# Expert rows by indirect DMA through DRAM in place of one-hot matmuls

## What was changed

What it does:

- In the loop over the first seven experts the gathers, scatters, `selT` and `sel` are gone. The normalized rows are written to DRAM (`h2_rows`) by POOL. DVE works out for each token its slot in each of its two experts (`places`), POOL scatters the token numbers to a table in DRAM (`tok_tab`, four indirect DMAs), loads it back as `tok_of`, and fetches the 128 rows of the next expert with one indirect DMA into `grow`. PE transposes `grow` ahead of tile 32 (8 transposes); ACT copies `gT_hi` after its tile 35, and DVE now takes `gT_lo` as the difference, after its tile 36. At chunk 3 PE waits for that.
- The expert's output is copied to `yrow` by ACT after tile 3, and POOL writes it to DRAM (`y_rows`). Nothing is added to x in the loop.
- The eighth expert is written out behind the loop (`body(..., last=True)`). It keeps `sel`, `selT` and the scatter for its own output. While it runs, POOL fetches the two expert rows of each token (four indirect DMAs of 512 KB), and DVE adds them to x with the weights `pairw` after tiles 26, 30, 34 and 42.
- The first gather, for expert 0, stays as it was, and so does the second sweep (now `overflow`). POOL makes two token-number columns `tok_i` at the program's start.

The core of the diff:

```diff
+            for t in range(TT):
+                pool.iota(tok_i[:, t:t + 1], pattern=[[0, 1]], base=P * t, channel_multiplier=1).then_inc(s["ids"], 1)
...
+            for t in range(TT):
+                pool.wait_ge(s["norm_h"], TT * 3 + t + 1)
+                pool.dma_start(h2_rows[t * P:(t + 1) * P, :], hbuf[:, t, :]).then_inc(s_h2, 16)
...
+            pool.wait_ge(s["slots_ready"], 1)
+            for k in range(TOP_K):
+                for t in range(TT):
+                    pool.indirect_dma_start(tok_tab[:, :], bass.IndirectOffsetOnAxis(ap=slot_of[:, k, t:t + 1], axis=0),
+                                            tok_i[:, t:t + 1], None).then_inc(s_slot, 16)
...
+            def fetch(e):
+                if e > 1:
+                    pool.wait_ge(s["gat_done"], e + 1)
+                pool.indirect_dma_start(grow[:, :], None, h2_rows[:, :],
+                                        bass.IndirectOffsetOnAxis(ap=tok_of[:, e:e + 1], axis=0)).then_inc(s_grow, 16)
+
+            fetch(1)
+            for e in range(NE - 1):
+                if e + 2 < NE:
+                    fetch(e + 2)
+                pool.wait_ge(s["ey"], e + 2)
+                pool.dma_start(y_rows[e * P:(e + 1) * P, :], yrow[:, :]).then_inc(s_yrow, 16)
+                pool.wait_ge(s_yrow, 16 * (e + 1))
+                pool.memset(singles[:, 4:5], 0.0).then_inc(s["yrow_free"], 1)
+            pool.wait_ge(s["rows_ready"], 2)
+            for k in range(TOP_K):
+                for t in range(TT):
+                    pool.indirect_dma_start(pair[k][:, t, :], None, y_rows[:, :],
+                                            bass.IndirectOffsetOnAxis(ap=yrow_of[:, k, t:t + 1], axis=0)
+                                            ).then_inc(s_pair, 16)
...
@@ block.vector @@
+                    def body(base, e, last):
+                        for j in range(N_EXP):
+                            split(At(base + j, e, N_EXP), EXP_COLS[j])
...
+                            if j == 36 and not last:
+                                dve.wait_ge(s["gat_hi"], At(2, e, 1).count())
+                                tt(gT_lo[:, :, :], two(6).rearrange("p (k n) -> p k n", k=KC),
+                                   gT_hi[:, :, :].bitcast(F32), ALU.subtract).then_inc(s["gat_lo"], 1)
+                            if last and j in (26, 30, 34, 42):
+                                u = (26, 30, 34, 42).index(j)
+                                k, t = u // TT, u % TT
+                                if u == 0:
+                                    dve.wait_ge(s["x_new"], 3 * TT)
+                                    dve.wait_ge(s["rows_ready"], 2)
+                                    dve.wait_ge(s_pair, 16 * TOP_K * TT)
+                                elif k:
+                                    dve.wait_ge(s["y_summed"], t + 1)
+                                stt(x[:, t, :], pair[k][:, t, :], pairw[:, k, t:t + 1], x[:, t, :], ALU.mult, ALU.add
+                                    ).then_inc(s["y_summed"], 1)
...
@@ block.tensor @@
                         pe.wait_ge(s["hT_lo"], halves(1))
-                            gather(0, e, 0)
+                        if not last:
+                            pe.wait_ge(s_grow, At(16, e, 16).count())
+                            transposes(two(6), grow[:, :], KC).then_inc(s["gat_done"], 1)
+                        pe.wait_ge(s["ey"], At(n + 1, e, 1).count())
                         for k in range(EC):
                             if k == 3:
+                                if not last:
+                                    pe.wait_ge(s["gat_lo"], At(2, e, 1).count())
                                 pe.wait_ge(s["h3_used"], halves(2))
                                 transposes(two(6), ehid[:, HC:FE], EC // 2).then_inc(s["hT_done"], 1)
...
+                        with pe.Fori(0, NE - 1) as e:
+                            body(base, e, False)
+                        body(base + (NE - 1) * N_EXP, None, True)
+                        pe.wait_ge(s["ey_lo"], 1)
+                        scatter(0, s["sct_done"])
+                        scatter(1, s["sct_done"], 0)
```

More of the change, by code:

```diff
@@ L173, in program @@
         mhalf = singles[:, 8:16]
+        tok_i = singles[:, 2:2 + TT].bitcast(I32)
         ss = sb("ss", [P, TT])
@@ new lines, in experts @@
+                    def experts(base):
+                        for k in range(2):
+                            act.wait_ge(s["gat_done"], k + 1)
+                            a((gT_hi, gT_lo)[k][:, :, :], two(6).rearrange("p (k n) -> p k n", k=KC), ACT.Copy
+                              ).then_inc(s[("gat_hi", "gat_lo")[k]], 1)
+                        with act.Fori(0, NE - 1) as e:
+                            body(base, e, False)
+                        body(base + (NE - 1) * N_EXP, None, True)
+                        act.wait_ge(w_used, base + NE * N_EXP)
+                        a(y_hi[:, :], two(4), ACT.Copy).then_inc(s["ey_hi"], 1)
@@ new lines, in experts @@
+                    def experts(base):
+                        select(slice(0, 1), 0, s["sel_ready"])
+                        weights()
+                        places()
+                        with dve.Fori(0, NE - 1) as e:
+                            body(base, e, False)
+                        body(base + (NE - 1) * N_EXP, None, True)
+                        y_low(s["ey_hi"], 1, s["ey_lo"])
+                        dve.wait_ge(s["y_summed"], TOP_K * TT)
+                        for t in range(TT):
+                            back(s["sct_done"], t + 1, s["sct_used"], t, slice(NE, NE + 1), 6 - 6 * t)
+                        dve.wait_ge(s["sct_used"], TT)
@@ L1825, in _, with gather @@
                     pe.wait_ge(s["rank_ready"], 2)
-                    def gather(c, e, k):
+                    def gather(k, done):
                         src = (h2_hi, h2_lo)[k]
@@ L1841, in scatter @@
                             last = mm(ps[:, bank + b, :], selT[:, sl], y_lo[:, cs], start=False, stop=True)
[L1842 to L1852, removed]
+                        last.then_inc(done, 1)
@@ new lines, in sel_T, with up_tile @@
+                    def sel_T(done):
+                        for t in range(TT):
+                            last = mm(ps[:, 6, t * P:(t + 1) * P], sel[:, t, :], ident_r[:, :], start=True, stop=True)
+                        last.then_inc(done, 1)
+                    def up_tile(base, j, e):
+                        wi, k = (j // KC) % 2, j % KC
+                        whs, wls = tile(At(base + j, e, N_EXP), HC)
+                        for b in range(2):
+                            cs = slice(b * HC // 2, (b + 1) * HC // 2)
+                            last = prod(ps[:, 2 * wi + b, 0:HC // 2], gT_hi[:, k, :], gT_lo[:, k, :],
+                                        whs[:, cs], wls[:, cs], k == 0, k == KC - 1)
+                        last.then_inc(w_used, 1)
@@ new lines, in experts @@
+                    def experts(base):
+                        pe.wait_ge(s["sel_ready"], TT)
+                        for b in range(2):
+                            mm(ps[:, 4 + b, :], selT[:, 0:P], y_hi[:, b * 512:(b + 1) * 512], start=True, stop=True)
+                        gather(0, s["gat_done"])
+                        pe.wait_ge(s["gat_hi"], 1)
+                        gather(1, s["gat_done"])
+                        with pe.Fori(0, NE - 1) as e:
+                            body(base, e, False)
+                        body(base + (NE - 1) * N_EXP, None, True)
+                        pe.wait_ge(s["ey_lo"], 1)
+                        scatter(0, s["sct_done"])
+                        scatter(1, s["sct_done"], 0)
@@ L1867, in experts @@
                                 if j == 9:
[L1868 to L1869 removed]
+                                    pe.wait_ge(s["sct_used"], pairs("sct", 1))
+                                    scatter(1, s["sct_done"])
                                 if j == 12:
[L1871 to L1874 removed]
```

267 lines of the change are left out of this document (184 added, 83 removed).

## The program it belongs to

```python
def swiglu(t, w1, w3, w2):
    return (jax.nn.silu(t @ w1) * (t @ w3)) @ w2

def moe_ffn(h, router_w, w1, w3, w2):
    t = h.reshape(-1, d)
    logits = (t @ router_w).astype(F32)
    top_logits, top_idx = lax.top_k(logits, TOP_K)
    top_w = jax.nn.softmax(top_logits, axis=-1)
    combine = jnp.sum(jax.nn.one_hot(top_idx, N_EXPERTS, dtype=F32) * top_w[..., None], axis=1)
    out = jnp.zeros_like(t)
    for e in range(N_EXPERTS):
        out = out + combine[:, e:e + 1].astype(t.dtype) * swiglu(t, w1[e], w3[e], w2[e])
```

## The kernel as it stood

| what | value |
|---|---|
| median of 3 runs | 1415.92 us (1413.58 to 1417.61) |
| span of the profiled execution | 1420.8 us |
| PE busy in the span | 1330.4 us (94%) |
| DVE busy, ACT busy | 956.9 us (67%), 817.5 us (58%) |
| start of the experts: first gather, first expert tile | 845.2 us, 858.5 us |
| last expert's output copied | 1404.5 us |
| bytes moved by DMA | 289.06 MB, 203 GB/s over the span |

### Profiler output for the unedited kernel

One profiled execution on the slowest core, in us unless ns is written; L12 is line 12 of the kernel. 1 busy time (PEld: TensorE's weight loads), 2 busy tenths in 40 slices (PEclk: granted clock), 3 DMA queues, 4 the chain that ended last, 5 costly groups with the idle time before them and its releaser, 6 DMA issues.

```text
span 1420.8 us, 20371 instructions
## 1 busy us (share of the span) xinstructions
PE 1330.4 (94%) x7066; PEld 1156.8 (81%) x7066; DVE 956.9 (67%) x1221; ACT 817.5 (58%) x1057; POOL 62.3 (4%) x114
## 2 busy tenths in 40 slices
PE   6999999989999998999999978999999999999996
PEld 5798787779999787799787767888888888989794
DVE  5657755655555444557755747888979797979795
ACT  4567423344444333567522427787878787878784
POOL 2800001000000001000000000000000000000000
PEclk9999999989999998998999968999999999999998
DMA  7544212556666453644122507998989898989892
GB/s 244 159 152 136 73 60 75 163 157 176 187 180 198 152 163 106 200 128 140 57 75 63 180 25 252 327 325 315 328 314 324 315 329 319 336 314 343 302 346 100
DMA packets 98971, 289.06 MB, mean 203 GB/s; under 512 B 10241, under 2 KB 26625, under 8 KB 98913
## 3 DMA queue, kind: packets, MB, share of 16 engines
q1 hardware_dynamic: 97168, 282.70, 59.6%
q0 software_dynamic: 1744, 5.60, 1.4%
HBM read 287.20 MB, written 1.05 MB: 203 GB/s over the span
## 4 chain that ended last, share of the span: by engine, by line
PE 86%; DVE 8%; issue 3%; ACT 2%; DMA 1%; POOL 1%; ACTq 0%; DVEq 0%; POOLq 0%
PE ps L1404 24%; PE ps L1406 23%; PE ps L1405 23%; PE ps L1832 2%; PE ps L1447 2%; DVE wlo L864 2%; PE ps L1666 1%; PE ps L1665 1%; PE ps L1705 1%; PE ps L1526 1%; PE ps L1546 1%; PE ps L1642 1%; PE ps L1704 1%; PE ps L1840 1%; PE ps L1841 1%
## 5 line engine op out<-in xcount | busy, mean ns | idle before, releaser
L864 DVE TENSOR_TENSOR wlo<-raw,whi 128x896 fp32r<-128x896 f32 (+4 forms) x614 | 650.1, 1087 | 279.9 <-ACT whi L531 275.9
L531 ACT ACTIVATE whi<-raw 128x896 fp32r<-128x896 f32 (+4 forms) x614 | 572.7, 949 | 286.6 <-PE ps L1406 281.9
L1404 PE MATMUL ps<-whi,aT_hi 128*128 128x448 f32 (+2 forms) x544 | 212.0, 390 | 10.0 <-DVE wlo L864 5.9
L1405 PE MATMUL ps<-wlo,aT_hi 128*128 128x448 f32 (+2 forms) x544 | 207.8, 382 | 0.0
L1406 PE MATMUL ps<-whi,aT_lo 128*128 128x448 f32 (+2 forms) x544 | 207.7, 382 | 0.0
L1404 PE MATMUL ps<-whi,gT_hi 128*128 128x448 f32 x512 | 192.4, 376 | 14.2 <-DVE wlo L864 13.7
L1406 PE MATMUL ps<-whi,gT_lo 128*128 128x448 f32 x512 | 187.8, 367 | 0.0
L1405 PE MATMUL ps<-wlo,gT_hi 128*128 128x448 f32 x512 | 187.4, 366 | 0.0
L1404 PEld LDWEIGHTS ps<-whi,aT_hi 128*128 128x128 f32 x544 | 105.9, 195 | 27.5 <-DVE wlo L864 6.7
L1404 PEld LDWEIGHTS ps<-whi,gT_hi 128*128 128x128 f32 x512 | 96.6, 189 | 33.6 <-DVE wlo L864 26.0
L1406 PEld LDWEIGHTS ps<-whi,aT_lo 128*128 128x128 f32 x544 | 105.5, 194 | 16.1
(11 more groups left out here) (360 smaller groups left out, 1838.2 us busy)
## 6 DMA issues: line engine op xcount, KB each, us to landing
raw<-in_moe_w SPq DMA_DIRECT2D x256, 448.0 KB, 4.7
raw<-in_moe_w SPq DMA_DIRECT2D x96, 512.0 KB, 6.5
raw<-in_dense_w SPq DMA_DIRECT2D x64, 448.0 KB, 3.6
raw<-in_w_in SPq DMA_DIRECT2D x32, 512.0 KB, 3.9
raw<-in_dense_w SPq DMA_DIRECT2D x28, 512.0 KB, 4.3
raw<-in_w_in SPq DMA_DIRECT2D x32, 384.0 KB, 3.9
raw<-in_w_out SPq DMA_DIRECT2D x16, 512.0 KB, 4.5
raw<-in_moe_w SPq DMA_DIRECT2D x32, 256.0 KB, 3.2
```

Of the source, the lines that this page charges most:

```text
L531: a(whi[:, t.c % SPL, 0:n], raw[:, t.c % RAW, 0:n], ACT.Copy).then_inc(w_hi, 1)
L864: tt(wlo[:, t.c % SPL, 0:n], raw[:, t.c % RAW, 0:n], whi[:, t.c % SPL, 0:n].bitcast(F32), ALU.subtract).then_inc(w_lo, 1)
L1404: mm(o, hi, rhi, start=start, stop=False, skip_group_check=skip)
L1405: mm(o, hi, rlo, start=False, stop=False, skip_group_check=skip)
```

## A guess before measuring

PE was taken to bound the kernel. Seven turns at 3.3 us (23.1) plus 4.2 in the eighth expert minus 0.25 gave 27 us off 1415.9: 1389 us, forecast range 1380 to 1398, or 1373 to 1409 with rivals 1 and 2.

## Timing with the edit

Change in run time: -1.8%.

| | before | changed |
|---|---|---|
| median | 1416.76 us (4 runs, 1413.58 to 1417.83) | 1393.18 us (4 runs, 1389.75 to 1397.76) |
| span of the profiled execution | 1420.8 us | 1389.1 us |
| ratio of the times | | 0.9823, 95% interval 0.9800 to 0.9845 |

A forecast was written before the change was run, and what follows sets the result against it.

The forecast's parts named there:

- What leaves PE: In each loop turn, two gathers, two scatters, `selT` and small gaps leave PE: 5.9 us off.
- eight transposes: In each loop turn, PE's added transposes of `grow` cost 0.8 us.
- The wait at chunk 3: In each loop turn, PE waits 1.1 us for `gT_lo`, behind four DVE pieces in a row.
- The wait at tile 12: In each loop turn, PE waits 0.7 us for `wlo`, once no scatter hides ACT's table load and Silu.
- The passage into the eighth expert: Leaving the loop's head, with ACT's table load there, saves PE 1.48 us once.
- The pairs in the eighth expert: Output write, four row fetches and three more DVE pieces cost 0 to 6.2 us; the middle, 3, was taken.
- What costs nothing: Slots and places on DVE, POOL's token table and the loop's row transfers are hidden: 0 in the sum.
- rival 2: Weight stream pays for the new bytes, up to 2.5 us a turn and 3 in the eighth expert; 1409 us, chance 0.14.
- The 0.25 us at the program's start: Two more POOL instructions ahead of the first `rows` load, which DVE's first norm awaits, cost 0.25 us.
- Rival 1: Pauses at chunk 3 and tile 12 do not come, or pairs are free: 15.6 us more off, 1373 us; chance 0.17.
- Rival 3: Slow indirect row fetches stall the eighth expert at tile 26; over 12 us each, the gain is gone; chance 0.07.
- The 358 GB/s: Skill's rule bounding a core's HBM-SBUF transfers, cited against free loop transfers: no turn under 64.4 us.

The follow-up runs named there:

- experiment 1: Changed kernel with PE's wait for `gT_lo` and the second seven transposes of `ehid` moved from chunk 3 to chunk 4; 1384.77 us.
- experiment 6: Changed kernel with the loop over the first seven experts written out on PE, ACT and DVE; 1382.35 us.
- experiment 7: Kernel before the change with its loops over the experts written out; 1412.95 us, ratio 0.9956 to the kernel before.
- experiment 2: Changed kernel with the eighth expert's four indirect 512 KB fetches replaced by plain 32 KB loads, DVE's additions kept; 1391.65 us.
- experiment 3: Changed kernel with the loop's fetches from expert 2 on and first six output writes cut from 512 KB to 32 KB; 1393.44 us.
- experiment 4: Changed kernel with each row fetch and output write in the loop made twice, the second to spare storage; 1392.88 us.
- experiment 5: Changed kernel with the eighth expert's four fetches issued one after another and DVE's additions moved to after tiles 30, 37, 42 and 46; 1391.03 us.

## Review

### Why the prediction was right, and where it was off

- **What leaves PE** (5.9 us in a turn) and **eight transposes** (0.8): the transposes take 0.80 us, from 1023.89 to 1024.69. A turn of 64.9 us was forecast and 64.9 is the mean of turns two to six. That it fits to 0.1 us is partly luck: what came in is about 0.2 us less than forecast, and so is what left.
- **The wait at chunk 3**: forecast 1.1, seen as 0.81 idle and worth 1.0 by the starts and by experiment 1. The sum of four DVE pieces was the right mechanism.
- **The wait at tile 12**: forecast 0.7; the terms that the prediction lists add up to 5.3 us and not to its 5.5, so they give 0.5. Seen are 0.5 between starts in the turn shown (0.34 of it named idle) and 0.7 in experiment 1's, and 0.1 more for the first matmul after the pause (998.67 - 998.36 = 0.31 us where the pitch is 0.20). Experiments 6 and 7 show its cause, a table load that only a scatter had hidden.
- **The passage into the eighth expert**: forecast 1.48 off, measured 1.1. The down part of the seventh turn is 21.86 us where the others have 22.95, and experiments 6 and 7 take the same 1.1 off every turn; the forecast took all of the head's loss for the table load's. The seventh turn as a whole is 63.3 us where the others are 64.9, but the other 0.5 is in its up part and does not repeat (seventh turns are 63.4 to 64.1 us in experiments 2 to 5, where the loop and chunk 3 are unchanged). In the table above the passage lies in the seven turns, which were forecast at 23.1 + 1.5 = 24.6 us off and gave 25.0.
- **The pairs in the eighth expert**: this term was mis-sized. The step "I take the middle, 3" should have been 5.8 us: 3.46 + 1.88 + 0.4 = 5.7 us of work and waits left the eighth expert, and it became 0.1 us longer. The choice between 0 and 6.2 us went by no row, though one could be had from the rows: a tile of 448 KB in each 1.2 us asks for 382 GB/s of the 419, so in the up part there was little room for 2 MB at once (an estimate). Experiment 2 puts 3.8 us of the 5.8 on the burst. Of the other 2 us, 1.2 are in the down part, where PE waits 1.06 us at chunk 3 for `ehid`, which has come in behind DVE's addition after tile 34; experiment 1's later chunk takes 0.7 of them back. Some 0.7 are in the up part, behind the additions after tiles 26 and 30, and are still there in experiment 2. The prediction named these additions and put nothing on them. No run took the additions out, so this split is read from the timelines.
- **What costs nothing**: the loop's transfers are free (experiments 3 and 4), which settles rival 2 for the loop. The slots and places and the token table are free too: from the first gather to the first expert tile both kernels take 12.8 us, and the first fetch was issued at 852.5 us, where PE needs it at 894. The 0.25 us at the program's start did not show: POOL issued the first `rows` load 0.16 us later, and DVE began no later than before.
- **Rival 1** (no new waits) did not come by itself; experiments 1, 5 and 6 bring it, and more. **Rival 2** came true in its smaller half: the bytes cost nothing in the loop, and the eighth expert gave back 2.8 us more than forecast. **Rival 3** falls: an indirect fetch of 128 rows took POOL 0.97 us to issue, and 7.6 us to land in the loop. In the burst each took 10 to 12 us, but side by side: the last had landed some 17 us after the first was issued, against the 48 that the rival needed, and DVE's first addition, 9 us later, waits for nothing. The delay for which the Trainium skill ("SBUF — State Buffer", section "SBUF: two separate sides") gives a mechanism is not seen: the four of the burst were issued within 6.5 us while DVE was 89% busy. Whether any of DVE's work there ran in the two-port mode that it speaks of, no run here shows, so the mechanism itself is not tested.
- **The 358 GB/s** of the Trainium skill ("DMA: Bandwidth & Descriptors", section "Where 436 GB/s comes from") is no bound in these runs: whole turns ran at 371 and 372 GB/s, and the 42 us of experiment 5 at 398. By that rule experiment 4's turn would have been 24.1 MB / 358 GB/s = 67.3 us (estimate); it was 64.8.

The total came out well because the misses are small against 27 us. In the stage of the experts the forecast was 27.3 us and the profiles give 24.9: 0.4 more in the seven turns, 2.8 less in the eighth expert. The median's 23.6 is 1.3 us less again, which is within the spread of the runs.

Missed altogether: the tile-12 wait and the head's wait are both the loop's doing, so writing the loop out is worth nearly twice as much in each turn after the change as before it.

### What to carry to other kernels

Where an in-order engine feeds another through a short ring, moving work off the bottleneck also takes away the cover of what the feeder did meanwhile: sum the feeder's pieces between two handovers and compare them with the new pace. Spare bandwidth is spent by the peak, not by the mean: 1 MB in each turn was free, 2 MB issued within 5 us cost 4 us, and the same 2 MB issued one after another cost about 1. And a hardware loop can cost state reloads at its head and inside, here two table loads in each turn, of which the written-out loop has none after the first; look at the order of instructions of a written-out copy to see what they are.

### What was not expected of the hardware

- A row gather by an indirect DMA is not much dearer than a plain transfer: 0.97 us to issue, against 0.57 for the plain writes of the same size in the loop. Landing takes 7.6 us, and those writes took 7.2.
- A matmul of 448 columns runs at a pitch of 0.20 us in some stretches and 0.205 in others of the same turn, at a granted clock of 1.00 in both; tiles 1 to 11 are 1.23 us apart in the changed kernel's turn and 1.20 in experiment 1's, and tiles 21 on the other way round. The pitch mostly changes where PE has paused or has done other work between two tiles, and then holds up to the next such place. I have no cause for it; it moves a turn by some 0.4 us.
